# Keys of two attention heads in three column chunks instead of four, and a later load of the last input part

### What does this kernel compute?

```python
def reference(...):
    hn = rms_norm(h, norm1[i])
    proj = hn @ w_in[i]                       # w_in: 1024 x 5376
    u_conv, u_pool, q, k, v, gates = jnp.split(proj, splits, axis=-1)
    y_a = conv_module(u_conv, ...)            # depthwise conv, 31 taps, 256 channels
    y_b = pool_mixer(u_pool, ...)             # trailing means over 2/4/8/16 tokens
    att = stick_breaking_attention(q, k, v)   # 4 heads of 128, causal, over all 1040 tokens
    y_c = att @ w_attn_out[i]
    g = jax.nn.sigmoid(gates)                 # 3 x 1024 gates
    mixed = g[:, :, 0] * y_a + g[:, :, 1] * y_b + g[:, :, 2] * y_c
    h = h + mixed @ w_o[i]
    h = h + gated_conv_mlp(rms_norm(h, norm2[i]), ...)
    return rms_norm(h, final_norm)[:, N_META:]
```

### Which lines change?

Heads 0 and 1 get three chunks of 256, 512 and 272 columns instead of four of 256, 256, 256 and 272. The 512-column chunk of both heads stands ahead of own unit 18 (gate 8); before, the two 256-column chunks that it takes the place of stood ahead of own units 15 and 16 (gates 5 and 6). So gates 5, 6 and 7 now run ahead of these keys. x_past part 4 is loaded ahead of STREAM position 20 instead of 18, that is after the slabs of gates 6 and 7 instead of ahead of them. The other numbers follow: there are two units less, and the steps around part 4 move with them. STREAM position 17 is gate 5's slab, 18 gate 6's, 19 gate 7's.

```diff
-        self.KEY_CHUNKS = (4, 4, 3, 3)
+        self.KEY_CHUNKS = (3, 3, 3, 3)
...
-LOAD_BEFORE = (None, 5, 12, 17, 18)
-HIGH_AFTER = (2, 4, 10, 15, 18)
-SQUARE_AFTER = (0, 0, 9, 16, 16)
+LOAD_BEFORE = (None, 5, 12, 17, 20)
+HIGH_AFTER = (2, 4, 10, 15, 20)
+SQUARE_AFTER = (0, 0, 9, 16, 19)
 STAT_AFTER = (3, 5, 14, 20, 24)
-SUM_AFTER = (0, 0, 11, 19, 20)
-
-
-KEYS_AT = (9, 10, 15, 15, 16, 16, 25, 26, 29, 31, 33, 34, 34, 34)
-
-KEY_SPLIT_AFTER = (6, 8, 28, 32)
+SUM_AFTER = (0, 0, 11, 18, 21)
+
+
+KEYS_AT = (9, 10, 18, 18, 25, 26, 29, 31, 33, 34, 34, 34)
+
+KEY_SPLIT_AFTER = (6, 8, 26, 30)
...
-    KEY_TILES = {4: [(NT - 2, NT), (NT - 4, NT - 2), (NT - 6, NT - 4), (FIRST, NT - 6)],
-                 3: [(NT - 3, NT), (NT - 6, NT - 3), (FIRST, NT - 6)]}
+    KEY_TILES = {True: [(NT - 2, NT), (NT - 6, NT - 2), (FIRST, NT - 6)],
+                 False: [(NT - 3, NT), (NT - 6, NT - 3), (FIRST, NT - 6)]}
 
     def key_tiles(h, c):
-        return KEY_TILES[s.KEY_CHUNKS[h]][c]
+        return KEY_TILES[("key", h, 0) in s.HELD][c]
```

### What does the profiler show before the change?

One profiled execution on the slowest core, in us unless ns is written; L12 is line 12 of the kernel. 1 busy time (PEld: TensorE's weight loads), 2 busy tenths in 40 slices (PEclk: granted clock), 3 DMA queues, 4 the chain that ended last, 5 costly groups with the idle time before them and its releaser, 6 DMA issues.

```text
span 346.5 us, 6244 instructions; the slowest of 8 cores (344.7 to 346.5 us)
## 1 busy us (share of the span) xinstructions
PE 337.9 (98%) x2512; PEld 320.1 (92%) x2512; DVE 176.2 (51%) x389; ACT 152.9 (44%) x279; POOL 88.8 (26%) x79
## 2 busy tenths in 40 slices
PE   8989999999999999999999999999999999999993
PEld 7989999999999987888888999999999999999992
DVE  1374889999733423444555441166443444434442
ACT  1163665103224824566655003486545455454524
POOL 3020551404332201200000111164444324443220
PEclk9999999999999999999999999999999999999998
DMA  5999999884443205954401999998999999990001
GB/s 148 322 331 328 317 331 323 235 251 129 123 121 123 61 2 135 311 166 168 133 0 35 255 321 307 342 363 279 291 326 314 303 315 335 309 333 13 1 2 61
DMA packets 20765, 74.16 MB, mean 214 GB/s; under 512 B 2304, under 2 KB 2560, under 8 KB 20352
## 3 DMA queue, kind: packets, MB, share of 16 engines
q1 hardware_dynamic: 20592, 73.50, 67.2%
q10 hardware_dynamic: 144, 0.26, 0.2%
HBM read 73.22 MB, written 0.52 MB: 213 GB/s over the span
## 4 chain that ended last, share of the span: by engine, by line
PE 90%; DMA 4%; SPq 2%; ACT 1%; issue 1%; DVE 0%; ACTq 0%
PE psum L1579 25%; PE psum L1326 14%; PE psum L1294 9%; PE psum L1293 9%; PE psum L1295 9%; DMA early_raw<-weights 4%; PE psum L1541 4%; PE psum L1598 3%; PE psum L1604 3%; PE psum L1600 3%; PE psum L1374 2%; PE psum L1511 2%; PE psum L1468 2%; PE psum L1451 1%; PE psum L1498 1%; SPq L685 1%
## 5 line engine op out<-in xcount | busy, mean ns | idle before, releaser
L1579 PEld LDWEIGHTS psum<-hn_normed,raw 128*128 128x128 f32 x672 | 78.3, 190 | 1.7
L1579 PE MATMUL psum<-hn_normed,raw 128*128 128x130 f32 x672 | 78.4, 274 | 0.0
L642 POOL TENSOR_TENSOR slab_lo<-raw,slab_hi 128x768 fp32r<-128x768 f32 x24 | 43.6, 1818 | 66.3 <-ACT slab_hi L931 66.3
L1326 PE MATMUL psum<-xg,raw 128*128 128x130 f32 (+2 forms) x368 | 47.5, 287 | 0.7 <-DMA raw<-weights 0.7
L1326 PEld LDWEIGHTS psum<-xg,raw 128*128 128x128 f32 x368 | 46.0, 196 | 1.3 <-DMA raw<-weights 1.2
L1255 DVE SCALAR_TENSOR_TENSOR acc<-psum,cols,acc 128x128 f32<-128x128 f32 x48 | 16.8, 351 | 46.9 <-ACT acc L962 46.9
L962 ACT ACTIVATE acc<-psum,cols 128x128 f32<-128x128 f32 x48 | 19.3, 453 | 29.7 <-PE psum L1579 29.5
L1293 PE MATMUL psum<-x_hi,wk_hi 128*128 128x256 f32 (+1 forms) x80 | 25.1, 314 | 0.0
L931 ACT ACTIVATE slab_hi<-raw 128x1024 fp32r<-128x1024 f32 x24 | 24.9, 1042 | 0.0
L1295 PE MATMUL psum<-x_hi,wk_lo 128*128 128x256 f32 (+1 forms) x80 | 24.3, 304 | 0.0
L1294 PE MATMUL psum<-x_lo,wk_hi 128*128 128x256 f32 (+1 forms) x80 | 24.3, 304 | 0.0
(11 more groups left out here) (202 smaller groups left out, 664.4 us busy)
## 6 DMA issues: line engine op xcount, KB each, us to landing
raw<-weights SPq DMA_DIRECT2D x114, 512.0 KB, 7.7
early_raw<-weights SPq DMA_DIRECT2D x13, 512.0 KB, 15.2
x_past<-x_past SPq DMA_DIRECT2D x2, 1024.0 KB, 17.1
raw<-weights SPq DMA_DIRECT2D x6, 256.0 KB, 8.3
x_past<-x_past SPq DMA_DIRECT2D x1, 1088.0 KB, 20.1
final_g<-final_norm SPq DMA_DIRECT2D x1, 512.0 KB, 7.1
x_past<-x_past SPq DMA_DIRECT2D x1, 384.0 KB, 11.4
own_block<-x_own SPq DMA_DIRECT2D x1, 324.0 KB, 3.6
```

The lines of the kernel that those rows point to most:

```text
L642: e.tensor_tensor(slab_lo[j % SPLITS][:, part], raw_of(("down", j))[:, :, :].rearrange("p k n -> p (k n)")[:, part], slab_hi[j % SPLITS][: ...
L1326: last = e.matmul(psum[:, unit_bank(u), 0:TC - t0], w[:, k, :], xg[:, k, t0:TC], start=k == 0, stop=k == KC - 1)
L1579: last = e.matmul(psum[:, UP_BANKS[j % 3] + which, 0:T], w[:, k, :], normed[:, k, :], start=k == 0, stop=k == KC - 1)
```

### How long did it take before?

| what | value |
|---|---|
| time, median of 3 runs | 347.29 us (347.21 to 347.92) |
| the profiled execution's own time | 348.3 us |
| its span, slowest core (core 0); the others | 346.5 us; 344.7 to 345.7 us |
| PE busy, share of the span | 337.9 us, 98% |
| DVE, ACT, POOL busy | 176.2, 152.9, 88.8 us |
| granted TensorE clock, mean of the cores | 0.996 to 1.0 |
| DMA | 74.16 MB, mean 214 GB/s |

### What happened to the run time?

Change in run time: +0.47%.

The change made the kernel slower: 349.18 us against 347.53 us of the kernel before, medians of 15 runs each, ratio 1.0047 with a 95% interval of 1.0032 to 1.0063. In some executions cores ran at a granted clock of 0.81 to 0.93; these are left out of the ratios, and where a chip had few others, the spans of the cores at full clock are compared instead.

What follows compares the result with a forecast made beforehand. It took TensorE (98% busy, full in the stretch) and the DMA engines (0.99 busy) as limits. Merging -0.74 us plus waits +1.9 us gave +1.2, shaded to +1.0: 348.3 us, range 346.7 to 349.1.

Steps and rivals of the forecast that it cites:

- Two limits lie side by side, TensorE and the DMA engines: In the stretch of the change TensorE is full and the DMA engines are 0.99 busy at 327 GB/s.
- TensorE loses about 1.9 us: Gates 5, 6 and 7 wait for slabs, so keys start at 53.3 instead of 51.38 us; uncertainty half a microsecond to 2.3.
- The merging saves 0.74 us: Heads 0 and 1: four 256-column units become two of 512, 11.66 us becoming 10.92 us on the path.
- The last input part's later load: x_past part 4 lands some 3.4 us later, at 54 us; its columns are first read near 79 us.
- Nothing behind gives it back: Work behind the moved gates has no slack on TensorE to recover the loss of about 1.9 us.
- The sum, +1.2 us shaded to +1.0: Whole kernel: -0.74 + 1.9 = +1.2 us, shaded since landings may overlap less than in order: 348.3 us.

### Why was the prediction wrong in size and right in direction?

**The main cause.** The change moves three gate units ahead of the keys, to a time at which their weight slabs are still on the way. On the profiled core 4 TensorE stood still 0.64 and 0.74 us for them, and the keys began 1.86 us later than without a wait: the slabs landed at 45.2 and 48.0 us, and the units started at 45.3 and 48.1. The stretch of TensorE's work that holds the moved units had taken 30.68 us; with the change its median over the cores was 31.6 us, and 31.3 and 31.6 us on two other chips. With half of these three slabs left unloaded the median wait fell to 0.1 us and the stretch to 30.2 us; the same edit on the kernel before changed nothing. With four chunks as before, but behind the three gates, the kernel was slower too (ratio 1.0027, 1.0014 to 1.0040). The wider matmuls give back only 0.56 us of TensorE's time. By an estimate that is worked out below, 0.4 to 0.5 us of the measured 1.65 us are not the waits': they lie outside the cores' spans.

**Point by point.**

- "Two limits lie side by side, TensorE and the DMA engines": held. Before the change TensorE was busy throughout the stretch, and the DMA engines 0.98 and more until the last moved key unit had ended (58.2 us on core 4), so whatever runs earlier on one meets the other. The forecast took the landings of the old trace and the amount of data that would stand ahead of each slab. For core 0 it gave 46.5, 49.7 and 50.9 us; core 4, which runs 1.6 us ahead of core 0, had 45.2, 48.0 and 49.3. That is within 0.3 us, but core 4 is among the cores that waited longest. Counted from the start of the stretch, gate 6's slab came 0.1 to 1.6 us earlier than forecast over the eight cores, gate 7's 0 to 1.5 us earlier, and gate 5's between 0.5 us earlier and 0.8 us later; on core 0 itself all three came earlier, by 0.5, 1.6 and 1.5 us. So the method gave the late end of the landings. The Trainium skill, "DMA: Bandwidth & Descriptors", section "Queues, rings and completion order", says that descriptors of one ring are consumed in ring order, though completion is not strictly first in, first out between copies. Here the trace agrees with the order: with part 4 put ahead of the two slabs again, and nothing else changed, gate 6 waited 3.51 us instead of 0.74 us, and the kernel took 352.74 us against 346.73 us of the kernel before on that chip (on core 4, 1.64 us of its loss by a lower clock behind the wait).
- "TensorE loses about 1.9 us": too large for the typical core, right for the slowest. The waiting was 0.45 to 2.0 us over the 8 cores of the profiled execution, median 1.5.
- "The merging saves 0.74 us": too large. Measured between the same two points it was 0.56 us (21.41 us with four chunks, 20.85 us with 512 columns, the same on every core within 0.02). The forecast took the 512-column price from a value tile, 5.46 us; a 512-column key unit took 5.56 us. For 48 pairs of matmuls 0.56 us is 11.7 ns for each matmul saved. The Trainium skill, "TensorE: Matmul & The Clock Gate", section "Back-to-back issue gap", gives N / 2.4 + 2.5 ns at full clock as the gap of an isolated matmul of N columns. By it, an estimate, 48 matmuls less would save 48 x 2.5 ns = 0.12 us; in this stream of matmuls with their weight loads the trace differs, and the measured 11.7 ns decides.
- The last input part's later load was to cost nothing, with the part landing at 54 us and read first near 79: the outcome held, the reading didn't. On core 4 it landed at 53.1 us, and ScalarE, not TensorE, reads it first: it had waited 0.87 us and began at 53.10 us (55.37 us on core 0 before the change). TensorE came to these columns' keys at 76.01 us and did not wait. So the slack is on ScalarE's side and much smaller than 25 us. The later load saved the larger wait just told.
- "Nothing behind gives it back": held. From the end of the stretch to the end of the span both kernels take 273.7 to 273.9 us.
- The sum, +1.2 us shaded to +1.0 and added to 347.29 us, is where the prediction failed: measured were +1.65 us, on 347.53. Waiting less merging is nearly right for the median core of the profiled execution, whose stretch grew by 0.95 us. But two terms stood at nothing. The time is that of the slowest core, and the sum priced one core: before the change all cores had the same stretch within 0.02 us, after it each core has its own wait, 0.45 to 2.0 us, and the metric takes the largest of eight. And the part of the time outside the longest span, 1.79 us before, grew to a median of 2.05 us. On the one chip where both the times and the spans of the two kernels can be compared, the time rose by 2.1 us: 0.9 us in the median core of a run (345.03 to 345.9 us), some 0.85 us more in the longest span (345.85 to 347.6 us), and some 0.35 us outside the spans. For the measured 349.18 us it can only be estimated: the changed kernel's longest span had a median of 346.9 us there, and the time before less the part outside, 347.53 - 1.79, gives 345.7 us for the kernel before, so some 1.2 us lie in the spans and the other 0.4 to 0.5 outside. The range, 346.7 to 349.1 us, was missed by 0.08 us, less than the 0.24 us by which its starting time was low: taken as a rise, 1.65 us is still inside it. The size of the terms is the failure; the narrow miss of the bound is chance.

**What stays open.** With 512-column matmuls in these units the time stood 1.69 to 3.47 us above the longest span (median 2.05, 44 executions), without them 1.68 to 1.86 us (median 1.79, 75 executions, those with waits at the gates among them). Splitting the 512 columns into two groups of 256 inside the unit, with the same order and loads, lengthened the longest span by 0.4 us and left the time at 349.73 against 349.72 us, in 5 and 3 executions. So by the medians about half of the 0.56 us that the merging gains on TensorE doesn't reach the time; how much exactly, these few executions don't show. That the longer part outside the spans goes with the 512-column form is shown by the runs; by what mechanism, no profile shows, as it lies before the first or after the last recorded instruction. The order with four chunks and the change never ran on the same chip, so their losses, 0.98 and 1.65 us, can't be set against each other. Why the cores wait so differently for the same slabs is open too.

### What carries over to other kernels?

Where a fixed list of work runs beside a full load queue, moving a unit earlier needs the landing time of its operand, taken from the trace of every core and corrected for the loads that pass or fall behind it; here, from one core's trace, that gave the landings of one waiting core within 0.3 us and was up to 1.6 us late for others. In these kernels the wait for data differed from core to core where the matmul work didn't, so on a metric of the slowest core its price is that of the worst core, not of the median one. Fewer and wider matmuls gained their fixed cost, here 11.7 ns each; 48 of them couldn't pay for a wait of over a microsecond.

### What did the runs show of the hardware?

- Eight cores running the same program on full load queues differ in when a slab lands against their own progress: the waits at the same gates were 0.45 to 2.0 us in one execution, and the same kernel's worst core had a stretch of 32.17 us on one chip and 32.83 us on another.
- The part of the time that is outside the longest span isn't constant: 1.68 to 1.86 us in 75 executions of kernels without the 512-column key matmuls, up to 3.47 us in 44 with them.
- With the change, idle gaps of 0.6 and 0.7 us on TensorE left its granted clock at 1.00. With part 4 put ahead of the slabs a gap of 3.5 us was followed by a granted clock of 0.67 over 5.2 us, and two gate units took 5.21 us instead of 3.57: there the wait cost a second time. This was on six of the eight cores; the other two had gaps of 2.96 and 3.38 us and kept 1.00, so the length of the gap alone doesn't tell.
